# Value pages of the cache fetched through GpSimd's queue instead of SyncE's

## The edit

The branch for `("values", n)` leaves SP's loop and goes into POOL's loop, in its place in the list of steps. The two helpers move out of SP's block and take the engine that issues. The waits, the slots, the semaphores and the transfers themselves are the same; on POOL the DMA goes out on POOL's own queue, in the order of POOL's own shares of the steps.

```diff
+    def load_page(eng, buf, slot, name, u):
+
+        at = page_of(u)
+        page = eng.value_load(pid[0:1, at:at + 1], min_val=0, max_val=POOLP - 1)
+        eng.dma_start(buf[:, slot, :],
+                     I[name][0].rearrange("n s h d -> (n s) (h d)")[bass.ds(page * PAGE, PAGE), :])\
+            .then_inc(sem(f"{name}_loaded{slot}"), 16)
+
+    def value_page_free(pool, u):
+
+        w = u - 32
+        if 4 <= w < 8:
+            pool.wait_ge(sem("scores_read"), 2)
+        elif w >= 8:
+            pool.wait_ge(sem("vpage_used"), u - 2 * VRING + 1)
+        elif u >= VRING:
+            pool.wait_ge(sem("vpage_used"), u - VRING + 1)
...
                         for u in range(4 * i, 4 * i + 4):
                             if u >= 4:
                                 take(sp, "kt", u - 4)
-                            load_page(kpage, u % 4, "cache_k", u)
-                    elif what == "values":
-                        for u in range(4 * i, 4 * i + 4):
-                            value_page_free(u)
-                            load_page(vpages, value_slot(u)[0], "cache_v", u)
+                            load_page(sp, kpage, u % 4, "cache_k", u)
...
+            elif what == "values":
+                for u in range(4 * i, 4 * i + 4):
+                    value_page_free(pool, u)
+                    load_page(pool, vpages, value_slot(u)[0], "cache_v", u)
             elif what == "lru_out":
                 copied(pool, "lru_state")
                 pool.dma_start(O["lru_state_prompt"][0], lrs[0:1, :]).then_inc(sem("lru_stored"), 16)
                 pool.dma_start(O["lru_state_sample"][0], lrs[1:1 + ND, :]).then_inc(sem("lru_stored"), 16)
```

More of the change, by code:

```diff
@@ L482, in load_mix @@
                         load_out(n // KT, 0, n % KT)
[L484 to L500, removed]
                 def load_h0(u):
```

## What the kernel has to compute

```
x += 0.5 * SwiGLU(RMSNorm(x))                                  # ffn 1
x += [FoX attention | Mamba-2 SSD | RG-LRU](RMSNorm(x) W_in) W_out   # mixer
x += 0.5 * SwiGLU(RMSNorm(x))                                  # ffn 2
y  = RMSNorm(x)
```

```
pk, pv = cache_k[page_table], cache_v[page_table]
s_past = einsum(q, pk) * scale + decay terms
pr     = softmax([s_past, s_new])
out    = einsum(pr[past], pv) + einsum(pr[new], v)
```

## The kernel as it stood

| | us |
|---|---|
| median of three runs | 2294.14 (2293.6 to 2295.75) |
| the profiled execution | 2286.04 |
| its span | 2284.9 |
| PE busy | 2219.1 (97%) |
| DVE / ACT / POOL busy | 1194.9 / 820.2 / 155.9 |
| wraw tile of w_in, 1024 KB, issue to landing (median) | 6.3 |
| vpages page, 256 KB | 4.0 |
| kpage page, 256 KB | 3.0 |

### Its profile

The page is one execution under the profiler, slowest core; times in us unless marked ns, Lnnn a source line. Parts: engine busy times, 40 slices in busy tenths (PEclk is TensorE's granted clock), DMA queues, the critical chain, the costliest instruction groups (busy, mean ns, idle before and its releaser), DMA issues.

```text
span 2284.9 us, 41945 instructions
## 1 busy us (share of the span) xinstructions
PE 2219.1 (97%) x17040; PEld 2154.8 (94%) x17040; DVE 1194.9 (52%) x1541; ACT 820.2 (36%) x798; POOL 155.9 (7%) x221
## 2 busy tenths in 40 slices
PE   6999999999999999999999899899999999999998
PEld 6999999999999999988888679899999999999997
DVE  5555445554445457556436666545444554445554
ACT  5333233333233343344343435433333333233333
POOL 2410000000000030100000202000000000000022
PEclk8999999999999999999999999999999999999999
DMA  7665665656666566656975555665566656566552
GB/s 190 172 169 153 166 167 163 167 159 170 166 166 164 148 163 198 184 165 187 287 220 176 165 148 172 169 166 163 158 167 165 168 157 167 161 166 166 158 158 93
DMA packets 696130, 386.51 MB, mean 169 GB/s; under 512 B 18216, under 2 KB 677836, under 8 KB 695192
## 3 DMA queue, kind: packets, MB, share of 16 engines
q1 hardware_dynamic: 691528, 378.79, 60.0%
q0 software_dynamic: 4112, 5.94, 1.0%
q10 hardware_dynamic: 384, 0.30, 0.0%
HBM read 373.86 MB, written 11.13 MB: 168 GB/s over the span
## 4 chain that ended last, share of the span: by engine, by line
PE 88%; DVE 4%; SPq 2%; ACT 2%; issue 2%; DMA 1%; ACTq 0%; POOL 0%; DVEq 0%; POOLq 0%
PE bank L792 28%; PE bank L794 28%; PE bank L793 28%; DVE wlo L1524 1%; SPq L488 1%; PE bank L817 1%; SPq L487 1%; PE bank L1084 1%; ACT whi L1208 1%; PE bank L999 0%; DMA kpage<-cache_k 0%; DMA vpages<-cache_v 0%; DVE xn_lo L1514 0%; PE bank L945 0%; PE bank L944 0%
## 5 line engine op out<-in xcount | busy, mean ns | idle before, releaser
L792 PE MATMUL bank<-xn_hi,whi 128*128 128x288 f32 x3536 | 1057.2, 299 | 22.3 <-DVE xn_lo L1514 10.8
L793 PE MATMUL bank<-xn_hi,wlo 128*128 128x288 f32 x3536 | 1047.9, 296 | 0.0
L794 PE MATMUL bank<-xn_lo,whi 128*128 128x288 f32 x3536 | 1044.2, 295 | 0.0
L1524 DVE TENSOR_TENSOR wlo<-wraw,whi 128x2048 fp32r<-128x2048 f32 (+3 forms) x341 | 726.5, 2130 | 391.6 <-ACT whi L1208 391.2
L1208 ACT CAST whi<-wraw 128x2048 fp32r<-128x2048 f32 (+3 forms) x341 | 605.4, 1776 | 748.0 <-PE bank L794 740.9
L792 PEld LDWEIGHTS bank<-xn_hi,whi 128*128 128x128 f32 x3536 | 667.6, 189 | 29.9 <-DVE wlo L1524 17.7
L794 PEld LDWEIGHTS bank<-xn_lo,whi 128*128 128x128 f32 x3536 | 670.7, 190 | 0.0
L793 PEld LDWEIGHTS bank<-xn_hi,wlo 128*128 128x128 f32 x3536 | 668.8, 189 | 0.3
L794 PE MATMUL bank<-h_lo,whi 128*128 128x288 f32 x1376 | 407.0, 296 | 0.0
L792 PE MATMUL bank<-h_hi,whi 128*128 128x288 f32 x1376 | 406.1, 295 | 0.0
L793 PE MATMUL bank<-h_hi,wlo 128*128 128x288 f32 x1376 | 404.9, 294 | 0.0
(11 more groups left out here) (355 smaller groups left out, 1136.1 us busy)
## 6 DMA issues: line engine op xcount, KB each, us to landing
wraw<-ffn_w_gate SPq DMA_DIRECT2D x86, 1024.0 KB, 5.9
wraw<-ffn_w_up SPq DMA_DIRECT2D x86, 1024.0 KB, 5.8
wraw<-ffn_w_down SPq DMA_DIRECT2D x64, 960.0 KB, 5.5
wraw<-w_in SPq DMA_DIRECT2D x40, 1024.0 KB, 6.3
wraw<-ffn_w_down SPq DMA_DIRECT2D x32, 832.0 KB, 5.2
kpage<-cache_k SPq DMA_DIRECT2D x64, 256.0 KB, 3.0
vpages<-cache_v SPq DMA_DIRECT2D x64, 256.0 KB, 4.0
wraw<-w_out SPq DMA_DIRECT2D x64, 256.0 KB, 3.4
```

Of the source, the lines that this page charges most:

```text
L792: pe.matmul(out, hi, rhs_hi, start=k == 0, stop=False)
L793: pe.matmul(out, lo, rhs_hi, start=False, stop=False)
L794: return pe.matmul(out, hi, rhs_lo, start=False, stop=k == nk - 1)
L1524: dve.tensor_tensor(tile_ap(wlo, s, nk), tile_ap(wraw, (base + j) % LOADS, nk), tile_ap(whi, s, nk).bitcast(F32), ALU.subtract).then_inc(s ...
```

## Forecast, written ahead of the run

TensorE, busy 97% of 2284.9 us, bounds the kernel. Wait 9.9 + clock 2.1 + start 0.5 - gain 4.3 = +8.2 us, giving 2302.3 us; likeliest case 2296.3 to 2306.8, upper end 2311 with late value pages.

## Measured

New time over old: 1.0057, so slower.

Eight runs of each kernel, taken together: before 2291.19 us (2286.90 to 2295.75), after 2303.93 us (2301.47 to 2309.07). The ratio is 1.0057, with a 95% interval of 1.0044 to 1.0070: 12.7 us slower, where the forecast said 8.2. The profiled execution of after took 2304.15 us with a span of 2303.1 us. That of before (2286.04 us) lay under its own median and that of after on it, so the two traces differ by 18 us, more than the medians do.

A forecast was written before the change was run, and what follows sets the result against it.

The forecast's parts named there:

- rival B: Key and value steps: value pages late in every step, eight losing 0.6 us each; sum 13.5 to 17.5 us; chance 0.17.
- The wait at values 13: Behind `lru_out` on POOL: pages 52 to 55 issue late, so PE waits 9.9 us, bounds 8.6 to 11.1.
- POOL's price of a page: POOL's queue: register load 0.67 plus issue 0.59, 1.26 us a value page, bounds 1.11 to 1.48.
- The clock: After PE's long wait near `lru_out`: half speed for 4.3 us costs 2.1 us, bounds 0 to 3.9.
- values 14 and 15: After the long wait: no further wait; if the clock holds, up to 1.2 us, not added to the 2.1.
- The start: Start of the stage: values 0 issued early on POOL into crowded transfers, cost 0.5 us, bounds 0 to 2.0.
- The key steps' gain: Key and value steps: 3.5 of 3.9 us key waits and 0.5 of 0.8 us value waits go.
- the burst: Twelve pages late in the stage: 0.3 us taken off the 1.99 us values wait at 1207.68.
- The ceiling of 6.7 us: Key and value stage: all PE's DMA waits, 3.9 us key and 2.8 us value, bound what the move can win.
- The falsifiers: Forecast wrong if PE's wait at values 13 is under 8 us, or if the steps don't get shorter.
- C: Key and value stage: SP runs ahead, 1.5 us of ScalarE waits also go; gain 8.2, sum 4.3 us; chance 0.14.
- D: Key and value stage: no gain, waits are the DMA engines' limit and move elsewhere; sum 12.5 us, 2306.6; chance 0.13.

The follow-up runs named there:

- the first experiment: Changed kernel with POOL's wait for the LRU state and its two stores moved behind the last value pages: 2294.40 us, 1.0018 of before.

## Review

### Why the prediction was right, and where it was not

The forecast was +8.2 us and the measured change +12.7. The largest term, the order of POOL's list with the clock behind it, was right in mechanism and nearly in size. The gain that was set against it had the wrong sign. The time still lies in the range, because the failed term was the smaller one and it failed towards slower, where the forecast's own case reached to +12.7 us and rival B pushed the end further: this part of the hit is luck. What B described, value pages late in nearly every step, is what the key steps show, though its sum (13.5 to 17.5 us) was too high.

**The wait at values 13** (9.9 us, bounds 8.6 to 11.1) came as forecast: 9.43 us, by the chain of copy, stores and four page issues. The timed price of the list order is 11.0 us with its clock (8.9 by the kernel with the stores last, which got some late values back), against 9.9 + 2.1 = 12.0.

**POOL's price of a page** was 1.26 us in the forecast and is 1.16 (0.61 + 0.55). The issue lies between the two rows of 0.49 and 0.59 us, and the register load was 0.61 instead of 0.67.

**The clock** cost 2.84 us, not 2.1. The rows of before showed it back 4.3 us after PE resumed; here it was still at 0.50 from 4 to 6 us after. Two falls of the clock were in no term: the one behind the wait of 2.11 us at 1136.63 in after, and the one in the late burst of the kernel with the stores last. That values 14 and 15 don't wait behind it was right, and so was that the two don't add up: with the clock kept, values 15 wait 1.48 us (forecast up to 1.2).

**The start** cost nothing (-0.33 us in the trace, 0.5 forecast): key pages issued there land after 6.3 us in the median, as in the earlier trace rows.

**The key steps' gain failed.** This is the step of the prediction that was wrong. The sentence that fell is "they land 4.0 us after issue in the median of before, at 10.0 us, against the 10.35 us at which PE wants them". The key waits went entirely (3.9, of which I took 3.5). But 0.5 us to be saved on value waits became 7.2 lost (0.84 to 8.0), and 0.3 on the burst became 1.3 lost. Rival B, to which I gave 0.17, had described it. The step's fault is that it put a median over all pages where the last page of each step was wanted, and took it from a schedule in which keys came after values: the fourth page's 3.45 us became 5.17. The other end was off too: where no step waits PE's pace is 10.18 us, and the 10.35 us that I took for it was what one step with a wait leaves when the row of the wait is taken off, 0.17 us too much. In the step at 1136.63 the wait took the clock down as well. The ceiling of 6.7 us for the gain was too low as well: the kernel with values read ahead wins 8.5 us in the trace of the stage and 11.9 (8.5 to 15.6) timed. The first experiment times this part by itself: 3.8 us faster by the forecast's terms, 4.1 us slower measured, of which 1.8 us (1.24 + 0.52) are late values that in after vanish in the long wait. So the miss of this part is 7.9 - 1.8 = 6.1 us, less the 1.0 us by which the list order came out cheaper: 5.1, against the 4.5 us by which the forecast was low. That the two nearly agree is no proof of the split: the interval of the first experiment alone is 2.8 us either way, and its trace has 2.8 us of slow clock in the burst that the trace of after has not.

**The falsifiers** that I named: the wait at values 13 wasn't under 8 us. The other one, that the steps don't get shorter, did strike: 11.5 us in the mean, 10.85 before. The direction stood all the same, because the failed term turned to the sign of the others.

**Rivals C and D.** C needed 7.9 us of gain and waits for ScalarE that vanish; they stayed. D had the waits move elsewhere for the limit of the DMA engines. The waits moved, but the limit was not bandwidth alone: the kernel with values read ahead moves the same bytes at 295 GB/s over the stage without any wait. The Trainium skill, "DMA: Bandwidth & Descriptors", section "Issuing engines are not separate DMA queues", says that a second issuer shares the same 16 DMA engines and saves time of issuing only. The runs agree: 0.9948 with SP alone and 0.9950 with keys on POOL. The Trainium skill, "SBUF — State Buffer", section "SBUF: two separate sides", has the rule of a port shared by VectorE and GpSimd, which the prediction set beside B. The trace of after shows nothing of it: the 64 issues took 550 ns in the mean, with VectorE busy for 52% of the span. It is no test of the rule, since no run here shows which VectorE instructions hold that port.

**What stays open.** How the DMA engines share themselves between the key and value pages in flight is seen only in the landing times and the busy share, not by queue. Whether fewer bytes of weights would help as fewer bytes of keys did wasn't run. And POOL's step from one page to the next is sometimes 0.8 to 1.2 us of idle instead of 0.6 (0.98 at 1094.10, 1.19 at 1228.49); what holds it wasn't tested. It isn't VectorE in these two places: in the trace it has nothing running then.

### What to carry to other kernels

Before moving transfers to another engine's queue, read what stands between the release of a buffer and its issue: here 0.6 us of register load per page, which can be read ahead of the wait, and this alone was worth 0.3 to 0.5% on the old queue where the move cost 0.6%. On the new queue, look for every wait that its engine already has between the moved instructions: a wait for a result that is made just before the transfer is wanted puts copy, store, issue and landing on the critical path. And a median landing time isn't the one that counts: take that of the transfer which is waited for, in the company that it will have after the change.

### What the hardware showed that I had not expected

- Taking a DMA issue apart from its register load changes the time of four pages on POOL from 4.25 (1114.96 to 1119.21) to 2.56 us, and on SP from 4.64 to 1.91 us, of which about 1 us was the first page held behind a weight tile. From one page to the next it is then 0.53 us on SP and 0.60 on POOL.
- A value page of 256 KB took 2.9 us to land on quiet engines, and as the fourth page beside key pages in after 4.3 to 6.1, while the mean over all pages of the stage stayed at 4.2 to 4.3.
- The move gives the value pages another kind of queue, as the page of the profile shows. The two rows of after; before has 691528 and 4112 packets there:
```profile
q1 hardware_dynamic: 682312, 362.01, 57.3%
q0 software_dynamic: 9232, 22.72, 3.3%
```
  The 64 pages took 9216 packets from SP and 5120 from POOL for the same 16.8 MB, so POOL's are larger, 3.3 KB in the mean against 1.8. Whether this changes how pages share the engines isn't shown.
- A gap of PE of only 2.11 us was followed by a lower clock. The window of after behind it, with the same columns as above:
```profile
1136.60:1148.40 11.80, 11.77 (x104) 10.49 (x105) 3.30 (x6) 3.86 (x5) 2.18 (x4) 0.86 0.81 236
```
  The step took 11.77 us without any wait, 1.6 us over PE's pace. The length of the gap doesn't settle it. In the key steps no gap of 1.9 us or less was followed by a fall. Later in the stage gaps of 1.99 us (weights held back), 2.79 (stores last), 2.90, 2.92 and 3.05 us in other kernels were, and one of 1.99 us in before and one of 2.88 us in after were not.
